# A hybrid GLA and HGRN2 layer on eight cores: keys of all four GLA heads while x arrives, squares summed on VectorE, weight pieces in a new order

## The chip, the cores and the metric

The kernel runs on the 8 cores of one Trainium2 chip. There is no traffic between cores: each core computes 64 of the 512 output rows, and reads all weights itself. The time of a run is the device time of the slowest core, in microseconds (us); the time of a kernel is the median of its runs.

## The reference, cut to what matters

```python
D_MODEL, SEQ, CHUNK = 2048, 512, 64          # one layer, batch 1
SPLIT_SIZES = (512, 512, 1024, 1024, 16, 1024, 1024, 1024, 1024)
#              gq   gk   gv    gg    glr hq    hf    hi    hg
h = rmsnorm(x, norm_w)
proj = h @ w_in
log_a = log_sigmoid(glr @ gla_w_up + gla_b_up) / 16
o_a = chunked_gated_linear_attention(gq, gk, gv, log_a, scale)       # 4 GLA heads, keys 128, values 256
o_a = head_rmsnorm(o_a, gla_norm_w) * silu(gg)
f = lb + (1 - lb) * sigmoid(hf)                                      # 8 HGRN2 heads, 128 and 128
o_b = chunked_gated_linear_attention(hq, 1 - f, hi, log(f), scale)
o_b = head_rmsnorm(o_b, hgrn_norm_w) * silu(hg)
out = rmsnorm(x + concat(o_a, o_b) @ w_out, final_norm_w)
```

S_t = diag(exp(log_g_t)) S_{t-1} + k_t v_t^T and o_t = S_t^T (scale * q_t): every output row needs the keys and decays of all rows before it. All is float32.

## The kernel before

**Work of one core.** A core holds its own 64 rows and, reversed, all earlier rows, 512 in all, transposed in `h` (model columns on the partitions, 16 blocks k of 128). It computes the keys and decays of all 512 rows for every head, but queries and gates of its own 64 rows only. Each float32 operand is split into a high part, made by ScalarE (a copy to a rounded type), and a low part, made by VectorE (the difference), and a product is three (keys) or two (own columns) passes of TensorE.

**The stream.** SyncE (SP) issues one list of transfers, `STREAM`, of 512 KB each, and TensorE, ScalarE and VectorE walk through the same list. `("x", i)` are the eight pieces of x. `("K", h, half)` is half of the key weights of one head (heads 0 to 3 GLA, 4 to 11 HGRN2), 24 matmuls of 512 columns in `key_product` for heads 2 to 11 and in `first_keys` for heads 0 and 1. `("C", g, q)` is one eighth of a group of 512 own columns (`C_GROUPS`: three groups of queries, four of gates), 4 matmuls in `own_product`. `("H", i)` are x again in rows, `("V", g, i)` the value weights, `("O", b, half)` the output projection. After its place n in the list, each engine runs the functions that its `todo` has at n (`at(n, f, ...)`), so a function's place is written out by hand: `LAST_X` is the place of the last piece of the x stage, `GLA_POS` holds offsets from it, `HG_POS` and `LATE_POS` offsets from the head's second key piece. Inside an engine all is in order: what stands behind a waiting instruction waits too.

**Slots.** The raw weights go through 5 slots (`RAW`), the split ones through 5 (`SPL`): ScalarE may split piece w only when TensorE has finished piece w - 5 (`piece_done`).

**The x stage.** For each piece of x, ScalarE makes `h_hi` (two operations, L655) and a copy of the own columns (L657), VectorE makes `h_lo` (two operations, L893) and a copy (L896); ScalarE squares the piece (`square`, L677), and GpSimd adds the squares up in `sq_sum` (L351, L353). GpSimd then makes the masks and the identity. TensorE multiplies heads 0 and 1, behind each piece of x, into `kb[0]` and `kb[1]`.

**After it.** TensorE does `low_rank` (32 matmuls), then `sum_squares`; ScalarE turns the sum into `rs_bc` (`inverse_rms`, L685, L686). TensorE's `rs_columns` transposes it; VectorE's `rs_columns` copies it and makes `lr_t`, from which TensorE's `decay_inputs` makes the decay logits z of each GLA head. ScalarE's `gla_log` (three operations), VectorE's `gla_scan` (L956, L958, two scans), ScalarE's `decay` and VectorE's `past_keys` (L979) finish the head's keys. `head_keys` (L944) copies the products out of their bank, times `rs_bc`. `turn` transposes a group of own columns, `scores(g)` makes the scores of four heads from all this, and `mix`, `values` and `out_product` follow in the V and O part of the stream.

In the list of before, the x stage has 12 places (8 x, and both pieces of heads 0 and 1), the next stage 20 K pieces and 56 C pieces, the last 4 C after the last K. The queue of each engine holds only its own instructions; SP's transfers of raw weights wait for `lo_ok` of the piece five before.

The line that orders the engines in the stretch the change touches is TensorE's wait for a bank:

```python
if half == 0:
    pe.wait_ge(k_read, h - 1)        # key_product: the bank of head h - 2 has been read
```

Of the kernel before, what the change touches and what calls it, by code (L numbers as in the profile page):

```python
# [26 lines left out]
P = 128  # L27
# [4 lines left out]
KT = D // P  # L32
# [21 lines left out]

C_GROUPS = [(C_GQ, "q", 0), (C_GG, "gate", 0), (C_GG + 512, "gate", 4), (C_HQ, "q", 1), (C_HG, "gate", 8),
            (C_HQ + 512, "q", 2), (C_HG + 512, "gate", 12)]

# [4 lines left out]
def make_stream():  # L62


    cs = iter([("C", g, q) for g in range(len(C_GROUPS)) for q in range(8)])
    take = lambda n: [next(cs) for _ in range(n)]
    s = [("x", 0), ("K", 0, 0), ("K", 1, 0), ("x", 1), ("x", 2), ("x", 3), ("K", 0, 1), ("K", 1, 1)]
    s += [("x", i) for i in range(4, 8)] + take(5)
    for i, n in enumerate((2, 3, 3, 3, 3, 2, 3, 2, 3, 2, 3, 2, 3, 2, 3, 2, 2, 2, 2, 4)):
        s += [("K", 2 + i // 2, i % 2)] + take(n)  # L70
    s += [("H", 0), ("H", 1)]
    for i in range(8):
        if i:
            s += [("H", i + 1)] if i < 7 else []
        s += [("V", 0, 2 * i), ("V", 0, 2 * i + 1)]
    os = iter([("O", b, half) for first, end in ((0, 8), (8, 12), (12, 16)) for half in range(2)
               for b in range(first, end)])
# [16 lines left out]

LAST_X = AT[("x", 7)]
GLA_POS = [dict(keys=6, z=6, scan=6, decay=8, scale=9), dict(keys=6, z=7, scan=8, decay=10, scale=11),
           dict(keys=13, z=11, scan=12, decay=13, scale=15), dict(keys=21, z=15, scan=16, decay=18, scale=22)]
HG_POS = dict(keys=4, log_sig=5, sig=6, log=8, scan=10, decay=11, hg_keys=11, scale=14)
LATE_POS = {8: dict(hg_keys=15, scale=17),
            10: dict(hg_keys=13, scale=16),  # L100
# [3 lines left out]
def k_at(h):  # L104
    return AT[("K", h, 1)]


def c_at(g):
    return AT[("C", g, 7)]


# [6 lines left out]
def cut(n):  # L118

    return sum(p[0] != "H" for p in STREAM[:n + 1])  # L120
# [20 lines left out]
def hymba_kernel(nc, xs, ws, lrx, wup2, par_d, xo, fn, out):  # L141
    with ExitStack() as ctx:
# [80 lines left out]
        y_banks = [ab[0], ab[1], vb[0], vb[1]]  # L223
        c_banks = [cb, tb]
        turn_banks = [vb[1]] * 6 + [kb[0]]
        z_banks = [ab[1], vb[0], ab[0], ab[1]]
# [29 lines left out]
        def slot(n):  # L256
            return W_AT[n] % SPL
# [37 lines left out]
        def score_pos(g):  # L295

            if g == 0:
                n = LAST_X
                return dict(args=n + 18, exp=n + 19, scale=n + 23, scores=n + 27, own=n + 31, gap=1, step=1)
            if g == 1:  # L300
# [16 lines left out]
        @block.sync  # L317
        def _(sp):
            for n, piece in enumerate(STREAM):
                if piece[0] == "x":  # L320
# [25 lines left out]
        def _(pool):  # L346
            step = Steps(pool, p_step)
            for i in range(8):
                pool.wait_ge(sq_in, i + 1)
                if i == 0:  # L350
                    step(pool.tensor_copy(sq_sum[:, :], sq[:, 0, :]))  # L351
                else:
                    step(pool.tensor_tensor(sq_sum[:, :], sq_sum[:, :], sq[:, i % 2, :], ALU.add))  # L353
                pool.sem_inc(sq_added, 1)
            step(pool.memset(ident[:, :], 0.0))
# [31 lines left out]
        def _(pe):  # L387
# [14 lines left out]

            def first_keys(half):

                if half == 0:
                    for h in range(2):
                        n = AT[("K", h, half)]
                        pe.wait_ge(hi_ok, n + 1)
                        key_blocks(n, h, half, range(2), (0,))
                for i in range(4):  # L410
                    for h in range(2):
                        n = AT[("K", h, half)]
                        pe.wait_ge(lo_ok, cut(max(n, AT[("x", 4 * half + i)])))
                        begun = half == 0 and i == 0
                        mm = key_blocks(n, h, half, range(2 * i, 2 * i + 2), (1, 2) if begun else (0, 1, 2))
                        if i == 3:
                            mm.then_inc(piece_done, 1)
# [188 lines left out]

            at(AT[("K", 0, 0)], first_keys, 0)
            at(LAST_X, first_keys, 1)
# [5 lines left out]
            for g in range(len(C_GROUPS)):  # L614
                at(c_at(g) + 6, turn, g)
            for g in range(3):
# [5 lines left out]
            for n, piece in enumerate(STREAM):  # L622
                kind = piece[0]
                if kind in "CO" or kind == "K" and piece[1] >= 2:
                    pe.wait_ge(lo_ok, cut(n))
# [17 lines left out]
        def _(act):  # L643
# [166 lines left out]

            act.dma_start(par[:, :], par_d).then_inc(par_in, 16)
            act.preload_act_table_set(LNEXP)
# [22 lines left out]
            gates = [g for g, c in enumerate(C_GROUPS) if c[1] == "gate"]  # L835
            for g in range(len(C_GROUPS)):
                at(c_at(g) + 6, copy_own, g)
                if g in gates:
                    at(c_at(g) + 11, gate_log_sig, gates.index(g), g)
                    at(c_at(g) + 12, gate_exp, gates.index(g))  # L840
            for g in range(3):
# [39 lines left out]
        def _(dve):  # L881
# [47 lines left out]
            def rs_columns():  # L929
# [5 lines left out]
                    lr_ok, 1)  # L935

            def head_keys(h):

# [215 lines left out]
            gate_groups = [g for g, c in enumerate(C_GROUPS) if c[1] == "gate"]  # L1154
            for g in range(len(C_GROUPS)):
                at(c_at(g) + 9, own_columns, g)
                if g in gate_groups:
                    at(c_at(g) + 11, gate_log_sig, gate_groups.index(g))
                    at(c_at(g) + 13, gates, gate_groups.index(g), g)
            for g in range(3):  # L1160
# [98 lines left out]
```

## Time and profile before

| what | us |
|---|---|
| median of three runs (lowest, highest) | 435.42 (434.43, 435.81) |
| profiled execution: span of its slowest core, core 5 | 434.1 |
| spans of all cores in it | 428.3 to 434.1 |
| TensorE busy (matmul) | 378.8 |
| VectorE busy | 327.3 |
| ScalarE busy | 276.5 |
| GpSimd busy | 61.8 |

The profiled execution has no separate time beside its span; the span lies 0.3 us under the fastest of the three runs and 1.3 us under their median. All rows come from core 5 of that one execution. Times in them are us from the start of the span.

### The profile page before, as it was taken

The page shows a single profiled execution, that of the slowest core. Times are in us where ns is not written, and L with a number is a line of the kernel's source. Part 1 is how long each engine was busy: PE and PEld are TensorE (multiplying, and loading weights), DVE is VectorE, ACT ScalarE, POOL GpSimd, SP SyncE. Part 2 cuts the span into 40 slices and gives each one's busy share as a digit, 9 for nine tenths or more (in the row PEclk, how much of TensorE's full clock was granted, in tenths as well). Part 3 has the DMA queues.
Part 4 walks back from the last instruction along what each step waited for, and adds up shares of the span by engine and source line. Part 5 has one row for each costly group of instructions (what it writes and reads, how often), then busy time and mean ns, then how long its engine had stood idle before and what let it go on. Part 6 is the DMA issues. An engine that isn't in the chain of part 4 may idle for free.

```text
span 434.1 us, 5911 instructions; the slowest of 8 cores (428.3 to 434.1 us)
## 1 busy us (share of the span) xinstructions
PE 378.8 (87%) x2192; PEld 320.6 (74%) x2192; DVE 327.3 (75%) x453; ACT 276.5 (64%) x388; POOL 61.8 (14%) x51
## 2 busy tenths in 40 slices
PE   0846999899999999999999977788999999988792
PEld 0534666678898888888888877778999879878660
DVE  2899617999955898599578899996385957568784
ACT  3893127677465887777758687673265756457774
POOL 0488950000000000000000243540000000000000
PEclk9995999999999999999999999899999999989988
DMA  7980523667872687677544878568133685996942
GB/s 200 331 311 0 177 67 114 227 195 243 252 232 97 194 274 244 210 237 231 163 151 159 266 226 267 190 205 282 51 98 98 203 280 152 313 308 197 296 140 48
DMA packets 23724, 86.06 MB, mean 198 GB/s; under 512 B 2800, under 2 KB 2928, under 8 KB 23568
## 3 DMA queue, kind: packets, MB, share of 16 engines
q1 hardware_dynamic: 23472, 85.40, 61.5%
q10 hardware_dynamic: 224, 0.29, 0.4%
q8 instruction: 17, 0.28, 0.3%
q14 instruction: 11, 0.09, 0.1%
HBM read 85.16 MB, written 0.52 MB: 197 GB/s over the span
## 4 chain that ended last, share of the span: by engine, by line
PE 62%; DVE 22%; DMA 7%; ACT 5%; issue 3%; SPq 1%; DVEq 0%; ACTq 0%
PE kb L394 26%; DVE w_split L904 9%; PE ab L524 8%; PE cb L426 5%; PE tb L426 4%; DMA raw<-ws 4%; DMA x_raw<-xs 3%; PE kb L586 3%; PE vb L541 2%; DVE h L893 2%; ACT w_split L672 2%; PE ab L497 2%; PE vb L502 1%; DVE mixed_in L1085 1%; DVE h_own L896 1%
## 5 line engine op out<-in xcount | busy, mean ns | idle before, releaser
L904 DVE TENSOR_TENSOR w_split<-raw,w_split 128x1024 fp32r<-128x1024 f32 x144 | 180.3, 1274 | 37.1 <-ACT w_split L672 31.1
L672 ACT ACTIVATE w_split<-raw 128x1024 fp32r<-128x1024 f32 x144 | 147.5, 1049 | 40.2 <-PE kb L394 30.8
L394 PE MATMUL kb<-h,w_split 128*128 128x512 f32 x576 | 141.1, 401 | 25.4 <-DVE h_own L896 12.1
L394 PEld LDWEIGHTS kb<-h,w_split 128*128 128x128 f32 x576 | 110.1, 193 | 53.3 <-DVE h_own L896 13.8
L524 PE MATMUL ab<-mixer,r_hi 128*128 128x256 f32 x384 | 72.8, 288 | 0.0
L524 PEld LDWEIGHTS ab<-mixer,r_hi 128*128 128x128 f32 x384 | 61.5, 195 | 0.8
L524 PE MATMUL ab<-mixer,r_lo 128*128 128x256 f32 x192 | 54.8, 286 | 0.0
L383 POOL TENSOR_TENSOR r_lo<-raw,r_hi 128x1024 fp32r<-128x1024 f32 x7 | 22.1, 3153 | 204.6 <-ACT r_hi L666 204.6
L780 ACT ACTIVATE mixed_in<-ab,par 128x256 fp32r<-128x256 f32 x48 | 22.6, 472 | 36.0 <-PE ab L524 35.9
L524 PEld LDWEIGHTS ab<-mixer,r_lo 128*128 128x128 f32 x192 | 37.5, 195 | 0.0
L1085 DVE SCALAR_TENSOR_TENSOR mixed_in<-ab,par,mixed_in 128x256 fp32r<-128x256 f32 x48 | 23.0, 481 | 15.2 <-ACT mixed_in L780 14.2
L426 PE MATMUL cb<-w_split,h_own 128*128 128x512 f32 x128 | 32.2, 395 | 0.0
L546 PE MATMUL vb<-w_split,mixed_in 128*128 128x256 f32 x128 | 19.0, 292 | 11.2 <-DVE mixed_in L1085 11.2
L426 PEld LDWEIGHTS cb<-w_split,h_own 128*128 128x128 f32 x128 | 23.8, 188 | 5.3 <-issue 0.5
L546 PEld LDWEIGHTS vb<-w_split,mixed_in 128*128 128x128 f32 x128 | 16.9, 196 | 12.6 <-DVE mixed_in L1085 12.6
L541 PE MATMUL vb<-w_split,mixed_in 128*128 128x256 f32 x128 | 21.3, 289 | 5.1 <-DVE mixed_in L1085 4.1
L426 PE MATMUL tb<-w_split,h_own 128*128 128x512 f32 x96 | 23.9, 391 | 0.0
L541 PEld LDWEIGHTS vb<-w_split,mixed_in 128*128 128x128 f32 x128 | 17.5, 191 | 6.5 <-DVE mixed_in L1085 5.2
L586 PE MATMUL kb<-w_split,mixed 128*128 128x512 f32 x64 | 18.0, 428 | 4.8 <-DVEq L1124 3.8
L893 DVE SCALAR_TENSOR_TENSOR h<-x_raw,par,h 128x512 fp32r<-128x512 f32 x16 | 19.8, 1279 | 2.8 <-ACT h_own L657 2.8
L426 PEld LDWEIGHTS tb<-w_split,h_own 128*128 128x128 f32 x96 | 17.9, 188 | 3.6
L353 POOL TENSOR_TENSOR sq_sum<-sq_sum,sq 128x1024 f32<-128x1024 f32 x7 | 19.5, 2784 | 4.0 <-ACT sq L677 3.1
(176 smaller groups left out, 411.2 us busy)
## 6 DMA issues: line engine op xcount, KB each, us to landing
raw<-ws SPq DMA_DIRECT2D x144, 512.0 KB, 4.8
x_raw<-xs SPq DMA_DIRECT2D x8, 512.0 KB, 13.4
raw<-xs SPq DMA_DIRECT2D x8, 512.0 KB, 4.8
x_res<-xo SPq DMA_DIRECT2D x1, 512.0 KB, 7.7
fnb<-fn SPq DMA_DIRECT2D x1, 512.0 KB, 9.6
out<-y_fin SPq DMA_DIRECT2D x1, 256.0 KB, 3.0
out<-y_fin ACTq DMA_DIRECT2D x1, 256.0 KB, 3.8
lr_raw<-lrx SPq DMA_DIRECT2D x1, 128.0 KB, 13.6
```

Source lines behind the costliest of these rows:

```text
L383: pool.tensor_tensor(r_lo[:, :, c], src, r_hi[:, :, c], ALU.subtract).then_inc(r_ok, 1)
L394: mm = pe.matmul(bank[:, :], a[:, s, cs], b[:, k, :], start=(k == 0 and j == 0), stop=(k == KT - 1 and j == 2))
L426: mm = pe.matmul(c_banks[g % 2][:, :], h_own[:, k, :], w[:, s, cs], start=(k == 0 and j == 0), stop=(k == KT - 1 and j == 1))
L524: mm = pe.matmul(ab[i % 2][:, 0:GC], r[:, j, bs], mixer[:, g, j, a, :], start=(j == 0 and m == 0), stop=(j == JT - 1 and m == 2))
L541: mm = pe.matmul(to.rearrange("p (m d) -> p m d", m=2), mixed_in[:, i % 2, h, :], w_split[:, slot(n), :, at + h * P:at + (h + 1) * P], sta ...
L546: mm = pe.matmul(to, mixed_in[:, i % 2, h, :], w[:, slot(n), h * 256:(h + 1) * 256], start=(b == 0 and c == 0 and j == 0), stop=(b == KT - ...
L586: mm = pe.matmul(out_banks[2 * half + c][:, :], mixed[:, b, :], w[:, slot(n), c * 512:(c + 1) * 512], start=(b == 0 and j == 0), stop=(b = ...
L672: act.activation(w_hi[:, w % SPL, :], raw[:, r % RAW, :], ACT.Copy).then_inc(hi_ok, 1)
L780: act.activation(mixed_in[:, i % 2, :, 0:OWN], ab[i % 2][:, 0:GC].rearrange("p (h t) -> p h t", h=HEADS), ACT.Copy, scale=par[:, b:b + 1]) ...
L893: mm = dve.scalar_tensor_tensor(out=h_lo[:, k, :], in0=src, scalar=par[:, k:k + 1], in1=h_hi[:, k, :], op0=ALU.mult, op1=ALU.subtract)
L904: dve.tensor_tensor(w_lo[:, w % SPL, :], raw[:, r % RAW, :], w_hi[:, w % SPL, :], ALU.subtract).then_inc(lo_ok, 1)
L1085: dve.scalar_tensor_tensor(out=mixed_in[:, i % 2, :, OWN:], in0=ab[i % 2][:, 0:GC].rearrange("p (h t) -> p h t", h=HEADS), scalar=par[:, b ...
```

## The change

The keys of all four GLA heads are computed behind each piece of x, from weight pieces of a new kind: a `C` group `FIRST`, whose piece i holds the rows of x piece i for all four heads (512 columns), 24 matmuls. They use the banks `kb[0]`, `kb[1]`, `cb` and `tb`. The additions of the squares go from GpSimd to VectorE; GpSimd begins with the masks. `sum_squares` stands ahead of `low_rank`. The parameters' transfer goes from ScalarE's queue to the head of SP's. After the x stage the list has 16 K pieces, with 2 and then 15 times 3 C pieces ahead of them, and the last 9 C pieces behind the last K. The second gate group and the second query group of `C_GROUPS` change places, and many hand-written places move.

```diff
+C_GROUPS = [(C_GQ, "q", 0), (C_GG, "gate", 0), (C_HQ, "q", 1), (C_GG + 512, "gate", 4), (C_HG, "gate", 8),
+            (C_HQ + 512, "q", 2), (C_HG + 512, "gate", 12), (C_GK, "keys", 0)]
+OWN_GROUPS = len(C_GROUPS) - 1
+FIRST = OWN_GROUPS
...
-    s = [("x", 0), ("K", 0, 0), ("K", 1, 0), ("x", 1), ("x", 2), ("x", 3), ("K", 0, 1), ("K", 1, 1)]
-    s += [("x", i) for i in range(4, 8)] + take(5)
-    for i, n in enumerate((2, 3, 3, 3, 3, 2, 3, 2, 3, 2, 3, 2, 3, 2, 3, 2, 2, 2, 2, 4)):
-        s += [("K", 2 + i // 2, i % 2)] + take(n)
+    s = []
+    for i in range(8):
+        s += [("x", i), ("C", FIRST, i)]
+    for i in range(16):
+        s += take(2 if i == 0 else 3) + [("K", GLA_H + i // 2, i % 2)]
+    s += list(cs)
...
-LAST_X = AT[("x", 7)]
-GLA_POS = [dict(keys=6, z=6, scan=6, decay=8, scale=9), dict(keys=6, z=7, scan=8, decay=10, scale=11),
-           dict(keys=13, z=11, scan=12, decay=13, scale=15), dict(keys=21, z=15, scan=16, decay=18, scale=22)]
+LAST_X = AT[("C", FIRST, 7)]
+GLA_POS = [dict(keys=3, z=6, scan=6, decay=8, scale=9), dict(keys=3, z=7, scan=8, decay=10, scale=11),
+           dict(keys=3, z=9, scan=10, decay=12, scale=14), dict(keys=3, z=12, scan=13, decay=15, scale=17)]
-LATE_POS = {8: dict(hg_keys=15, scale=17),
+LATE_POS = {4: dict(keys=6, log_sig=9, sig=10, log=12, scan=15, decay=16, hg_keys=21, scale=23),
+            5: dict(log_sig=9, sig=10, log=12, scan=14, decay=15, hg_keys=16, scale=18),
+            6: dict(keys=7, log_sig=8, sig=9, log=10, scan=12, decay=13, hg_keys=14, scale=16),
+            8: dict(hg_keys=15, scale=17),
...
+def turn_at(g):
+
+    return c_at(g) + (3 if g in (1, 3) else 0)
...
+        k_banks = [kb[0], kb[1], cb, tb] + [kb[h % 2] for h in range(4, 12)]
...
-                return dict(args=n + 18, exp=n + 19, scale=n + 23, scores=n + 27, own=n + 31, gap=1, step=1)
+                return dict(args=n + 18, exp=n + 19, scale=n + 22, scores=n + 26, own=n + 30, gap=1, step=1)
...
+            sp.dma_start(par[:, :], par_d).then_inc(par_in, 16)
...
-            for i in range(8):
-                pool.wait_ge(sq_in, i + 1)
-                if i == 0:
-                    step(pool.tensor_copy(sq_sum[:, :], sq[:, 0, :]))
-                else:
-                    step(pool.tensor_tensor(sq_sum[:, :], sq_sum[:, :], sq[:, i % 2, :], ALU.add))
-                pool.sem_inc(sq_added, 1)
...
+            def first_keys(n, q):
+
+                s = slot(n)
+
+                def products(passes):
+                    for h in range(HEADS):
+                        for kk in range(2):
+                            k, c = 2 * q + kk, kk * 512 + h * P
+                            for j in passes:
+                                a, b = ((w_hi, h_hi), (w_hi, h_lo), (w_lo, h_hi))[j]
+                                mm = pe.matmul(k_banks[h][:, :], a[:, s, c:c + P], b[:, k, :],
+                                               start=(k == 0 and j == 0), stop=(k == KT - 1 and j == 2))
+                    return mm
+
+                if q == 0:
+                    pe.wait_ge(hi_ok, n + 1)
+                    products((0,))
+                pe.wait_ge(lo_ok, cut(n))
+                products((1, 2) if q == 0 else (0, 1, 2)).then_inc(piece_done, 1)
...
-                if q == 0 and g >= 2:
-                    pe.wait_ge(c_read, g - 1)
+                if q == 0:
+                    if g >= 2:
+                        pe.wait_ge(c_read, g - 1)
+                    else:
+                        pe.wait_ge(k_read, g + 3)
...
+            at(LAST_X, sum_squares)
             at(LAST_X, low_rank)
-            at(LAST_X, sum_squares)
             at(LAST_X + 3, rs_columns)
             at(LAST_X + 5, decay_inputs, range(3))
...
-            act.dma_start(par[:, :], par_d).then_inc(par_in, 16)
...
-                at(AT[("x", min(i + 1, 7))], square, i)
-            at(LAST_X + 5, inverse_rms)
+                at(AT[("C", FIRST, i)], square, i)
+            at(LAST_X + 3, inverse_rms)
...
+            def add_squares(i):
+                dve.wait_ge(sq_in, i + 1)
+                if i == 0:
+                    step(dve.tensor_copy(sq_sum[:, :], sq[:, 0, :]))
+                else:
+                    step(dve.tensor_tensor(sq_sum[:, :], sq_sum[:, :], sq[:, i % 2, :], ALU.add))
+                dve.sem_inc(sq_added, 1)
...
-                step(dve.tensor_tensor(to, kb[h % 2][:, :], rs_bc[:, :], ALU.mult))
+                step(dve.tensor_tensor(to, k_banks[h][:, :], rs_bc[:, :], ALU.mult))
...
+            for i in range(8):
+                at(AT[("C", FIRST, i)] + 1, add_squares, i)
             at(LAST_X, low_rank_weights)
-            at(LAST_X + 5, rs_columns)
+            at(LAST_X + 4, rs_columns)
```

## Rows read from the trace of the kernel before

**Rows 1.** The page: busy time, TensorE and its granted clock in 40 slices, one transfer.
```profile
PE 378.8 (87%) x2192; PEld 320.6 (74%) x2192; DVE 327.3 (75%) x453; ACT 276.5 (64%) x388; POOL 61.8 (14%) x51
...
PE   0846999899999999999999977788999999988792
...
PEclk9995999999999999999999999899999999989988
...
par<-par_d ACTq DMA_DIRECT2D x1, 26.0 KB, 6.5
```

**Rows 2.** Busy time by stage: start:end, length, engines (xcount), clock, DMA share, GB/s.
```profile
10.45:59.60 49.15, 37.00 (x133) 25.22 (x134) 38.15 (x33) 26.89 (x38) 38.13 (x39) 0.90 0.59 197
59.60:121.40 61.80, 58.95 (x256) 45.71 (x255) 52.39 (x85) 40.47 (x53) 1.39 (x1) 1.00 0.60 192
121.40:243.70 122.30, 122.30 (x670) 103.40 (x670) 95.04 (x142) 87.20 (x121) 0.00 (x0) 1.00 0.63 201
243.70:296.00 52.30, 41.55 (x308) 39.51 (x307) 48.69 (x66) 39.88 (x58) 22.07 (x7) 0.97 0.72 229
296.00:434.00 138.00, 119.03 (x828) 106.74 (x828) 90.56 (x123) 78.08 (x115) 0.00 (x0) 0.97 0.59 188
```

**Rows 3.** Timeline of the x stage: start, duration in us, engine, line, operation.
```profile
10.45 5.26 PE L394 MATMUL kb<-h,w_split 128*128 128x512 f32 x12 [10.45 <-ACT w_split L672]
...
10.63 0.23 DVE L896 CAST h_own<-h 128x128 fp32r<-128x128 f32 x1
...
13.90 1.42 DVE L893 SCALAR_TENSOR_TENSOR h<-x_raw,par,h 128x512 fp32r<-128x512 f32 x2 [0.77 <-ACT h_own L657]
...
28.09 3.11 POOL L353 TENSOR_TENSOR sq_sum<-sq_sum,sq 128x1024 f32<-128x1024 f32 x1 [0.18 <-POOL sq_sum L353]
...
28.92 5.59 DVE L893 SCALAR_TENSOR_TENSOR h<-x_raw,par,h 128x512 fp32r<-128x512 f32 x2
...
36.86 13.63 PE L394 MATMUL kb<-h,w_split 128*128 128x512 f32 x48 [9.27 <-DVE h_own L896]
...
44.15 3.80 DVE L904 TENSOR_TENSOR w_split<-raw,w_split 128x1024 fp32r<-128x1024 f32 x3
...
50.33 0.40 PE L451 MATMUL ab<-h,lrw 128*32 128x512 f32 x1
```

**Rows 4.** The chain that ended last, in order of time: start, us, engine, tile, line.
```profile
57.87 1.72 PE vb L460 x4
...
119.67 0.84 PE vb L444 x8
...
134.00 2.72 PE cb L426 x12
136.72 5.44 PE kb L394 x24
```

**Rows 5.** Timeline of TensorE after the x stage.
```profile
62.19 0.60 PE L467 MATMUL vb<-ident,rs_bc 128*128 128x128 f32 x4
...
64.56 1.12 PE L476 MATMUL ab<-lr_t,wup 32*128 32x512 f32 x2
```

**Rows 6.** Timeline of ScalarE in the same stretch.
```profile
65.72 0.69 ACT L698 ACTIVATE z_abs<-ab,par 128x512 f32<-128x512 f32 x1 [3.68 <-PE ab L476]
```

**Rows 7.** Timeline of VectorE in the same stretch.
```profile
64.87 0.67 DVE L944 TENSOR_TENSOR keys<-kb,rs_bc 128x512 f32<-128x512 f32 x1
...
67.85 0.75 DVE L956 TENSOR_SCALAR t<-ab,par 128x512 f32<-128x512 f32 x1 [1.40 <-ACT z_abs L700]
...
71.15 2.36 DVE L904 TENSOR_TENSOR w_split<-raw,w_split 128x1024 fp32r<-128x1024 f32 x2
73.43 0.74 DVE L956 TENSOR_SCALAR t<-vb,par 128x512 f32<-128x512 f32 x1
...
76.47 1.23 DVE L904 TENSOR_TENSOR w_split<-raw,w_split 128x1024 fp32r<-128x1024 f32 x1
77.61 0.62 DVE L979 TENSOR_TENSOR keys<-keys,cum 128x447 f32<-128x447 f32 x1
```

More of the change, by code:

```diff
@@ L52 @@
 PARTS = 3
-C_GROUPS = [(C_GQ, "q", 0), (C_GG, "gate", 0), (C_GG + 512, "gate", 4), (C_HQ, "q", 1), (C_HG, "gate", 8),
-            (C_HQ + 512, "q", 2), (C_HG + 512, "gate", 12)]
+C_GROUPS = [(C_GQ, "q", 0), (C_GG, "gate", 0), (C_HQ, "q", 1), (C_GG + 512, "gate", 4), (C_HG, "gate", 8),
+            (C_HQ + 512, "q", 2), (C_HG + 512, "gate", 12), (C_GK, "keys", 0)]
+OWN_GROUPS = len(C_GROUPS) - 1
+FIRST = OWN_GROUPS
 PAR_NW, PAR_BUP, PAR_ON, PAR_L0, PAR_L1, PAR_END = 0, 16, 20, 36, 44, 52
 def make_stream():
-    cs = iter([("C", g, q) for g in range(len(C_GROUPS)) for q in range(8)])
+    cs = iter([("C", g, q) for g in range(OWN_GROUPS) for q in range(8)])
     take = lambda n: [next(cs) for _ in range(n)]
-    s = [("x", 0), ("K", 0, 0), ("K", 1, 0), ("x", 1), ("x", 2), ("x", 3), ("K", 0, 1), ("K", 1, 1)]
-    s += [("x", i) for i in range(4, 8)] + take(5)
-    for i, n in enumerate((2, 3, 3, 3, 3, 2, 3, 2, 3, 2, 3, 2, 3, 2, 3, 2, 2, 2, 2, 4)):
-        s += [("K", 2 + i // 2, i % 2)] + take(n)
+    s = []
[4 more added lines that the diff above has]
+    s += list(cs)
     s += [("H", 0), ("H", 1)]
@@ L104, in k_at @@
 def k_at(h):
-    return AT[("K", h, 1)]
+    return AT[("K", h, 1)] if h >= GLA_H else LAST_X
 def c_at(g):
     return AT[("C", g, 7)]
+def turn_at(g):
+    return c_at(g) + (3 if g in (1, 3) else 0)
 def pos(h, what):
@@ L401, in key_product @@
                 key_blocks(n, h, half, range(8)).then_inc(piece_done, 1)
[L403 to L417, printed above, removed]
+            def first_keys(n, q):
[14 more added lines that the diff above has]
+                products((1, 2) if q == 0 else (0, 1, 2)).then_inc(piece_done, 1)
             def own_product(n, g, q):
                 s = slot(n)
-                if q == 0 and g >= 2:
-                    pe.wait_ge(c_read, g - 1)
+                if q == 0:
[3 more added lines that the diff above has]
+                        pe.wait_ge(k_read, g + 3)
                 for kk in range(2):
@@ L605, in at @@
                 todo.setdefault(n, []).append((f, a))
-            at(AT[("K", 0, 0)], first_keys, 0)
-            at(LAST_X, first_keys, 1)
+            at(LAST_X, sum_squares)
             at(LAST_X, low_rank)
-            at(LAST_X, sum_squares)
             at(LAST_X + 3, rs_columns)
@@ L613, in _ @@
             at(pos(0, "scan") + 2, decay_inputs, range(3, 4))
-            for g in range(len(C_GROUPS)):
-                at(c_at(g) + 6, turn, g)
+            for g in range(OWN_GROUPS):
+                at(turn_at(g) + 6, turn, g)
             for g in range(3):
@@ L623, in _ @@
                 kind = piece[0]
-                if kind in "CO" or kind == "K" and piece[1] >= 2:
+                if kind == "C" and piece[1] == FIRST:
+                    first_keys(n, piece[2])
+                elif kind in "COK":
                     pe.wait_ge(lo_ok, cut(n))
@@ L835, in _ @@
             gates = [g for g, c in enumerate(C_GROUPS) if c[1] == "gate"]
-            for g in range(len(C_GROUPS)):
+            for g in range(OWN_GROUPS):
                 at(c_at(g) + 6, copy_own, g)
                 if g in gates:
-                    at(c_at(g) + 11, gate_log_sig, gates.index(g), g)
-                    at(c_at(g) + 12, gate_exp, gates.index(g))
+                    at(turn_at(g) + 11, gate_log_sig, gates.index(g), g)
+                    at(turn_at(g) + 12, gate_exp, gates.index(g))
             for g in range(3):
@@ L1154, in _ @@
             gate_groups = [g for g, c in enumerate(C_GROUPS) if c[1] == "gate"]
-            for g in range(len(C_GROUPS)):
-                at(c_at(g) + 9, own_columns, g)
+            for g in range(OWN_GROUPS):
+                at(turn_at(g) + 9, own_columns, g)
                 if g in gate_groups:
-                    at(c_at(g) + 11, gate_log_sig, gate_groups.index(g))
-                    at(c_at(g) + 13, gates, gate_groups.index(g), g)
+                    at(turn_at(g) + 11, gate_log_sig, gate_groups.index(g))
+                    at(turn_at(g) + 13, gates, gate_groups.index(g), g)
             for g in range(3):
```

## The prediction

> **What bounds the kernel now.** I read the page first [rows 1]: TensorE is busy for 378.8 of 434.1 us, VectorE 327.3. So the share alone says "TensorE"; the slices say where not: the first fifth and the middle. The windows by stage [rows 2] show four different limits. Up to 59.6 us (the x stage, `low_rank` and `sum_squares`) TensorE is busy 37.0 of 49.2 us. From there to the first `scores` at 121.4 us it works 59.0 of 61.8 with VectorE at 52.4: nearly balanced. From 121.4 to the last K product at 243.7 TensorE has no idle time at all: here only less work for it, or work moved elsewhere, gains. From 243.7 to 296 VectorE is busy 48.7 of 52.3 us, TensorE 41.6: VectorE is the limit. Behind 296 the change touches nothing but the moment it starts.
>
> In the x stage the timeline [rows 3] shows why TensorE idles. Two L893 take 1.42 us, and 5.59 us while GpSimd's L353 (up to 3.11 us each) runs; the low parts come late and TensorE stands 9.3 us before 36.86. After that idle the slices of the granted clock fall to 5 tenths, the 1.2 GHz level [rows 1], and the 48 products take 13.6 us, against 24 in 5.44 us, 10.9 us for 48, in a full-speed stretch [rows 4].
>
> **The x stage after.** TensorE's products in it grow from 96 to 192, and K pieces after it fall from 20 to 16. A K piece is 5.44 us [rows 4], so 4 x 5.44 = 21.8 us of TensorE work move to the front. Total work is the same.
> Is there data? ScalarE was busy 26.9 of 49.2 us in this stage [rows 2] and gets some seven splits more, at 1.1 us: 34, still under TensorE's 43.5. VectorE needs 1.42 + 0.23 [rows 3], 1.14 for the split (two in 2.36 [rows 7]) and as much again for the added square, about 4.3 us with the small waits. That is GpSimd's work taken over: 8 x 1.2 = 9.2 us on VectorE, against the lost stretches such as 5.59 instead of 1.42; both lie under TensorE's 5.44 per pair. DMA moves 16 pieces and, at the 197 GB/s mean of a stage in which it is idle 41% [rows 2], reaches about 330 when busy: 1.6 us a piece, 3.2 a pair. So TensorE bounds the stage. If the cover goes and VectorE's pair costs 5.44 or more, each 0.1 us above costs 0.8 in the sum.
> The masks move from behind the squares into this stage. Bounds from rows: three splits under the masks take 3.80 us, 1.27 each against 1.18 [rows 3, 7], so 0.1 each; L893 under L353 shows the other end, 4 us. I take the small one since these mask operations are the same.
> There is a rule that speaks against this: the Trainium skill, "SBUF — State Buffer", section "SBUF: two separate sides", has VectorE and GpSimd share one port pair as an exclusive lock, held for a whole instruction when VectorE reads two SBUF inputs and GpSimd reads SBUF. By it each mask operation can stop a split outright, as each added square did. The trace of the masks shows 0.1 us per split, because they are short; by the rule, as an estimate, the early pairs would lose about a split's length each, and the slack of 1.1 us per pair would hide that too.
> The parameters' transfer took 6.5 us beside the first x piece [rows 1]; put ahead of it, it could gain some tenths or delay x by the 0.4 us of one issue. I start TensorE at 11.0 instead of 10.45. The first 12 products ran at half speed (5.26 us, 0.44 each [rows 3]); so piece 0 is 5.3 + 12 x 0.227 = 8.0, ending at 19.0, and seven more at 5.44 end at 57.1. `sum_squares` 1.7 [rows 4]: 58.8. `low_rank`, from 50.3 to 57.9 before [rows 3, 4], less waits 7.4: 66.2. Before, this mark was 59.6, with 21.8 us less done: a gain of 15.2 us here.
>
> **What is given back behind it.** I walk the list with VectorE one split per 1.14, a GLA scan 3.04 (73.43 to 76.47 [rows 7]), past keys 0.54, a head's keys 0.85, and TensorE 0.907 per C piece (2.72 for three [rows 4]); head keys and past keys from their rows with the small wait behind each [rows 7].
> `rs_bc` is ready at 60.2, the four head keys at 63.7, under `low_rank`. But TensorE's `rs_columns` stands behind K(4,0) at place 3: two C and that K end at 73.5. VectorE, which has split place 4, stands in its `rs_columns` from 65 to 74, and behind it the split of place 5. `lr_t` is done 1.5 us after the transposes begin (62.19 to 63.7 [rows 5, 7]), 75.0; split 5 at 76.2; TensorE, out of work at 74.7, idles 1.5. Place 5 ends at 77.1, z of head 0 reaches ScalarE 1.1 later (64.6 to 65.7 [rows 5, 6]), VectorE's scan begins 2.1 after that (67.85 [rows 7]), at 80.3, and split 7, which is K(4,1), begins 3.3 later (71.15), at 83.6, done 84.8. TensorE has three z (2.8, from 64.56) and place 6 until 80.8: it idles 4.0. Before, K(2,0) with its 5.44 us lay under just this chain; that cover is gone.
> K(4,1) ends at 90.3. VectorE until split 11: four splits, two scans, one past keys = 11.2, 96.0. TensorE has 3 C and the fourth z, 3.6, to 93.9: idle 2.1. K(5,0) ends at 101.5. VectorE: four splits, two past keys, one head's keys, a scan, `bounds` 1.2 = 10.8, 106.8; TensorE has 2.7: idle 2.6. From there VectorE's list (twelve splits and the pair operations, some 25 us) and TensorE's (K(5,1), nine C, two K, one `turn` 0.84 [rows 4], 25.4) run even; `scores(0)` starts at 132.2 instead of 121.4. Then 10 K and 36 C are left, before 14 and 35: 20.9 us less. So of 15.2 us 10.1 are left: 20.9 - 10.8.
>
> **The middle.** Before, 122.3 us from the scores to the last K. After, four K (21.8) and four C (3.6) fewer: 96.9, last K at 229.1, 14.6 us earlier. Per K and three C, TensorE has 8.2 us, and with its share of turns and scores some 9.5. VectorE had 95.0 us of work in 122.3, 78% [rows 2]; less eight splits of 1.14 it has 86 in 96.9, 89%, or 8.4 per K and three C. I take 2 us of new waits for that, and for the granted clock falling after the 4.0 us idle; bounds: nothing, and 6 us.
>
> **The end of the list.** Nine C pieces instead of four follow the last K, so the V stage begins with five more splits for VectorE, the limit there: 5 x 1.14 = 5.7. The stage's 52.3 become 58.0, ending at 229.1 + 58.0 + 2 = 289 against 296: 7 us earlier. If VectorE weren't the limit there, TensorE's five C cost 4.5 and part of its 10.8 us of idle time vanishes: that is the lower bound, 10 us more gain. The swap of two `C_GROUPS`, `turn_at` and the new `LATE_POS` are costed at nothing: same operations, several places ahead of their readers; if a cover is missed, a wait like the 2 to 4 us above results.
>
> Sum against the profiled execution: 434.1 - 7 = 427.1; the median of the runs is 1.3 above the span, so 428.4.
>
> **Rivals.**
> 1. More gain: the waits after the x stage (10.2 us idle by the walk) and VectorE's bound in the V stage turn out smaller, since ScalarE and VectorE run ahead by five slots. For it: before, idle from 59.6 to 121.4 was 2.9 us. Against: the order of `rs_columns` behind K(4,0). Price: 5 to 12 us more gain, 416 to 423.
> 2. The front gain is eaten later: ScalarE (39.9 busy of 52.3 in the V stage [rows 2], five splits and head work more) or VectorE add 4 to 6 us after 229. Time 432 to 435.
> 3. Slower: VectorE becomes the limit from place 27 to 63. At nine groups of a K and three C, 9.5 us each for TensorE, the whole gain of 7 is gone when VectorE needs more than 10.3 per group, waits included, where I count 8.4; at 11 it would be 435.4 + 9 x 0.7 = 442. For it: 52.4 of 61.8 in the stage before, in-order waits on `log_ok` and `exp_ok`. Against: no idle time of TensorE at 78% in the middle now, and 11% still free.
> 4. The change doesn't do its work: each pair waits for VectorE or for the clock, which stays at 1.2 GHz, in the x stage. At 5.3 us per 12 products all eight pairs would cost 84 instead of 43.5, far slower; one or two pairs more at half speed cost 5 us each and give 433 to 438. Against: TensorE has no gap from piece 1 on.
>
> **How the numbers follow.** Forecast (424 to 431.5) 0.5; rival 1, 0.2; rival 2, 0.13; rival 3, 0.1; rival 4, 0.07. A difference under 0.3% (1.3 us) can't be told from none. Faster: 0.5 + 0.2 + 0.09 of rival 2 + 0.02 of rival 4 = 0.81; same: 0.04 + 0.02 = 0.06; slower 0.13. The range takes rivals 1 and 2 nearly whole: 417 to 435. The likeliest case's own range is 424 to 431.5.
>
> **What would show it.** In the changed profile: L353 gone and L893 at 0.75 us each; TensorE busy from 17 to 57 us with 8 x 24 products and a granted clock of 1.0; `sum_squares` near 57; VectorE waiting some 8 us for the transposes near 65 to 74; TensorE idle 3 to 5 us ahead of K(4,1); `scores(0)` near 132, last K near 229 to 231, the first eight V blocks done near 289. Wrong it would be if the products of the x stage end after 62, if TensorE shows idle time of more than 6 us between the two scores, or if the V stage isn't VectorE's.

## The result: 447.74 us, 2.8% slower than before

| | before | after |
|---|---|---|
| median, us (lowest, highest) | 435.02 (434.43, 435.81) | 447.74 (446.79, 449.86) |
| profiled execution, span of its slowest core | 434.1 | 444.5 (device time 446.79) |

The ratio is 1.0279, with a 95% interval of 1.0246 to 1.0313. The forecast was 428.4 with a range of 417 to 435; rival 3, at 442, came nearest. In some executions the cores of one die show a lower granted clock and the time is longer; times, medians and ratios here are of the undisturbed executions alone.

The page after, busy time and the slices, against [rows 1]: TensorE is 9 us busier with the same 2192 matmuls, and its granted clock (PEclk) is below 9 tenths in seven slices instead of five, the lowest (5) now behind the x stage and not in it.
```profile
PE 387.8 (87%) x2192; PEld 325.2 (73%) x2192; DVE 319.3 (72%) x461; ACT 275.8 (62%) x388; POOL 38.5 (9%) x43
...
PE   1999998698999499989999978698999989978782
...
PEclk9999999598999979989999998999999999999988
```

The windows by stage of the kernel after (columns as in [rows 2]): x stage to the end of `low_rank`, then to `scores(0)`, to the last K, to the first `mix`, to `scores(2)`, to the end.
```profile
9.70:64.90 55.20, 55.20 (x229) 42.16 (x230) 39.20 (x48) 31.97 (x45) 7.85 (x11) 1.00 0.63 201
64.90:134.50 69.60, 62.63 (x246) 47.05 (x244) 51.77 (x84) 42.69 (x56) 1.38 (x1) 0.90 0.55 166
134.50:246.30 111.80, 102.62 (x558) 85.10 (x558) 82.03 (x128) 74.17 (x105) 0.00 (x0) 0.95 0.59 182
246.30:259.00 12.70, 10.36 (x46) 7.11 (x44) 10.86 (x13) 10.28 (x13) 0.10 (x1) 1.00 0.86 279
259.00:317.40 58.40, 49.36 (x372) 47.81 (x372) 48.00 (x69) 38.26 (x57) 21.67 (x7) 0.94 0.79 239
317.40:444.00 126.60, 107.62 (x749) 95.93 (x748) 84.91 (x114) 74.43 (x109) 0.00 (x0) 0.98 0.61 187
```
TensorE has no idle time in the first stage. Between the scores and the last K, where it had none before [rows 2], it now has 9.2 us, and what it does there runs partly at half speed (clock 0.95). The same marks on the two slowest cores:

| stretch | before | after | difference | forecast |
|---|---|---|---|---|
| start to `scores(0)` | 121.4 | 134.5 | +13.1 | +10.8 |
| `scores(0)` to last K | 122.3 | 111.8 | -10.5 | -23.4 |
| last K to first `mix` | 3.5 | 12.7 | +9.2 | +5.7 with the next |
| first `mix` to `scores(2)` | 59.0 | 58.4 | -0.6 | |
| `scores(2)` to the end of TensorE | 119.9 | 119.2 | -0.7 | 0 |

The span was forecast at 427.1 and is 444.5. Of these 17.4 us, 12.9 lie between `scores(0)` and the last K, 2.9 in the two stretches behind it and 2.3 ahead of `scores(0)`; the end gives 0.7 back. The other 1.9 us of the median's miss are outside the stretches: it lies 3.2 us above this span, where 1.3 were taken over from the kernel before.

TensorE's timeline of the kernel after (start, duration, engine, line, operation, and in brackets the idle time before it) shows the stretch that was walked:
```profile
66.57 5.61 PE L401 MATMUL kb<-h,w_split 128*128 128x512 f32 x24
72.01 0.60 PE L481 MATMUL vb<-ident,rs_bc 128*128 128x128 f32 x4
...
74.82 1.20 PE L440 MATMUL cb<-w_split,h_own 128*128 128x512 f32 x4 [1.29 <-DVE w_split L917]
75.95 1.12 PE L490 MATMUL ab<-lr_t,wup 32*128 32x512 f32 x2
...
83.57 8.58 PE L401 MATMUL kb<-h,w_split 128*128 128x512 f32 x24 [3.39 <-DVE w_split L917]
...
106.55 7.35 PE L401 MATMUL kb<-h,w_split 128*128 128x512 f32 x24 [1.72 <-DVE w_split L917]
...
134.46 3.50 PE L511 MATMUL ab<-q_dec,keys 128*64 128x64 f32 x32
```
K(4,1) starts at 83.6, 1.2 us from the forecast of 84.8. What the walk left out is that two K products behind idle time run partly at 1.2 GHz: they take 8.6 and 7.4 us, where the undisturbed ones of this view show 5.6, and the granted clock is 0.64 from 83.6 to 92.0 and 0.76 from 106.55 to 113.7.

And the middle, the same view:
```profile
146.87 2.88 PE L440 MATMUL cb<-w_split,h_own 128*128 128x512 f32 x12
155.65 1.94 PE L458 MATMUL vb<-fold,c_out 128*128 128x64 f32 x8 [5.89 <-DVEq L1084]
157.34 7.63 PE L401 MATMUL kb<-h,w_split 128*128 128x512 f32 x24
...
193.67 1.20 PE L440 MATMUL cb<-w_split,h_own 128*128 128x512 f32 x4 [1.47 <-DVE w_split L917]
195.61 7.30 PE L401 MATMUL kb<-h,w_split 128*128 128x512 f32 x24 [0.75 <-DVE w_split L917]
```
The transposes of group 1 (`turn`, place 30) wait 5.9 us for `own_scores`, which VectorE ends at place 32. Two later splits come late as well. VectorE's timeline in front of that wait:
```profile
134.12 1.23 DVE L917 TENSOR_TENSOR w_split<-raw,w_split 128x1024 fp32r<-128x1024 f32 x1 [0.53 <-ACT w_split L686]
143.21 1.23 DVE L917 TENSOR_TENSOR w_split<-raw,w_split 128x1024 fp32r<-128x1024 f32 x1 [7.86 <-ACT w_split L686]
```
It stands still for nearly all of `scores(0)`, since ScalarE does:
```profile
141.41 0.82 ACT L736 ACTIVATE keys<-logit,oml,noml 128x512 f32<-128x512 f32 x1 [7.32 <-PE vb L519]
```
That is `hg_keys` of head 4 at place 28, which needs the buffer `keys` that the scores read.

### The profile page after: what moved, and what is told of

The parts are those of the page before. It is cut to its first block, busy times and chain, and to the rows that moved or that the text cites. A ratio compares the mean times of both kernels' runs of the same rounds, so it can differ in the third digit from the quotient of the medians.

```text
span 444.5 us, 5912 instructions; the slowest of 8 cores (438.9 to 444.5 us)
## 1 busy us (share of the span) xinstructions
PE 387.8 (87%) x2192; PEld 325.2 (73%) x2192; DVE 319.3 (72%) x461; ACT 275.8 (62%) x388; POOL 38.5 (9%) x43
## 4 chain that ended last, share of the span: by engine, by line
PE 49%; DVE 25%; DMA 10%; ACT 8%; issue 7%; DVEq 0%; SPq 0%; ACTq 0%
DVE w_split L917 12%; PE kb L401 11%; DMA raw<-ws 8%; PE ab L538 8%; PE kb L420 5%; ACT w_split L686 4%; PE cb L440 3%; PE cb L420 3%; PE tb L420 3%; PE vb L555 2%; PE kb L600 2%; PE ab L511 2%; DMA raw<-xs 1%; DVE cum L971 1%; PE vb L516 1%
## 5 line engine op out<-in xcount | busy, mean ns | idle before, releaser
L401 PE MATMUL kb<-h,w_split 128*128 128x512 f32 x384 | 98.8, 417 | 7.3 <-DVE w_split L917 7.2
L401 PEld LDWEIGHTS kb<-h,w_split 128*128 128x128 f32 x384 | 77.1, 203 | 27.1 <-DVE w_split L917 10.3
L440 PE MATMUL cb<-w_split,h_own 128*128 128x512 f32 x128 | 33.9, 403 | 3.8 <-DVE w_split L917 3.8
L420 PE MATMUL kb<-h,w_split 128*128 128x512 f32 x96 | 24.9, 409 | 9.7 <-ACT w_split L686 9.7
L1106 DVE SCALAR_TENSOR_TENSOR mixed_in<-ab,par,mixed_in 128x256 fp32r<-128x256 f32 x48 | 22.9, 480 | 14.4 <-ACT mixed_in L794 13.5
L440 PEld LDWEIGHTS cb<-w_split,h_own 128*128 128x128 f32 x128 | 23.1, 188 | 12.3 <-DVE w_split L917 6.4
L420 PEld LDWEIGHTS kb<-h,w_split 128*128 128x128 f32 x96 | 19.0, 199 | 13.8 <-ACT w_split L686 9.7
L560 PEld LDWEIGHTS vb<-w_split,mixed_in 128*128 128x128 f32 x128 | 17.2, 199 | 10.5 <-DVE mixed_in L1106 10.5
```

The costliest lines, as they stand in the source:

```text
L401: mm = pe.matmul(bank[:, :], a[:, s, cs], b[:, k, :], start=(k == 0 and j == 0), stop=(k == KT - 1 and j == 2))
L420: mm = pe.matmul(k_banks[h][:, :], a[:, s, c:c + P], b[:, k, :], start=(k == 0 and j == 0), stop=(k == KT - 1 and j == 2))
L440: mm = pe.matmul(c_banks[g % 2][:, :], h_own[:, k, :], w[:, s, cs], start=(k == 0 and j == 0), stop=(k == KT - 1 and j == 1))
L560: mm = pe.matmul(to, mixed_in[:, i % 2, h, :], w[:, slot(n), h * 256:(h + 1) * 256], start=(b == 0 and c == 0 and j == 0), stop=(b == KT - ...
L1106: dve.scalar_tensor_tensor(out=mixed_in[:, i % 2, :, OWN:], in0=ab[i % 2][:, 0:GC].rearrange("p (h t) -> p h t", h=HEADS), scalar=par[:, b ...
```

## The experiments

Fifteen kernels, each with its forecasts and its result. The places are those of the code; times "per stretch" are medians over the eight cores of the profiled execution, read from TensorE's timelines. TensorE's own work between `scores(0)` and the last K, at full clock and without waits, is 96.9 us in the changed order (the 122.3 us of before less four K and four C pieces) and 101.4 where five more own pieces, the C pieces, stand in it.

| kernel | time | ratio to before (95%) | `scores(0)` at | to last K | to `mix` |
|---|---|---|---|---|---|
| before | 435.0 | | 119.9 | 122.3 | 3.5 |
| after | 447.7 | 1.028 (1.025 to 1.031) | 133.8 | 111.6 | 12.5 |
| turn1_late | 445.2 | 1.023 (1.021 to 1.026) | 133.7 | 108.2 | 12.9 |
| keys4_late | 447.2 | 1.027 (1.023 to 1.030) | 132.8 | 110.6 | 12.9 |
| both_late | 446.2 | 1.026 (1.024 to 1.028) | 133.9 | 109.2 | 12.8 |
| rs_early | 443.7 | 1.020 (1.016 to 1.024) | 128.5 | 112.4 | 12.5 |
| tail4 | 439.9 | 1.009 (1.007 to 1.012) | 133.2 | 112.2 | 4.8 |
| combo | 434.4 | 0.997 (0.994 to 0.999) | 127.8 | 111.5 | 4.8 |
| half_split | 435.5 | 0.999 (0.997 to 1.001) | 129.3 | 104.4 | 11.5 |
| half_turn | 433.3 | 0.995 (0.993 to 0.997) | 129.7 | 102.3 | 11.4 |
| half_combo | 423.6 | 0.972 (0.969 to 0.975) | 122.7 | 106.4 | 4.4 |
| spl4 | 456.7 | 1.052 (1.046 to 1.057) | 135.2 | 115.3 | 13.4 |
| sq_spl4 | 437.8 | 1.005 (1.004 to 1.007) | 114.9 | 125.3 | 6.3 |
| **sq_only** | **428.0** | 0.982 (0.981 to 0.984) | 111.6 | 122.2 | 3.5 |
| sq_plus | 429.1 | 0.987 (0.984 to 0.989) | 114.3 | 122.2 | 3.5 |
| sq_par | 427.6 | 0.982 (0.980 to 0.985) | 111.6 | 122.2 | 3.5 |
| pool_sq | 449.6, one run | | 135.1 | 111.5 | 12.6 |

**The single waits of the middle.**
```diff
-    return c_at(g) + (3 if g in (1, 3) else 0)
+    return c_at(g) + {1: 7, 3: 3}.get(g, 0)          # turn1_late, both_late
-LATE_POS = {4: dict(keys=6, ..., hg_keys=21, scale=23), 5: dict(..., hg_keys=16, ...),
-            6: dict(keys=7, log_sig=8, sig=9, ..., scale=16),
+LATE_POS = {4: dict(keys=6, ..., hg_keys=24, scale=25), 5: dict(..., hg_keys=17, ...),
+            6: dict(keys=9, log_sig=10, sig=11, ..., scale=17),   # keys4_late, both_late
```


> The changed kernel with the second group's transposes (turn, own columns and gate work of group 1) four places later, at place 34 instead of 30 behind LAST_X. Changed kernel: 447.7 us; there TensorE stands 5.9 us before these transposes, behind own_scores, and the K product behind them takes 7.6 instead of 5.4 us. Theory A (places written for another rhythm: TensorE waits at place 30 for what VectorE makes at place 32): 4 to 9 us less, 439 to 444. Theory B (ScalarE's and VectorE's backlog from the 7 to 8 us they stood still during scores(0) sets the pace whatever the place): the wait only moves to the next split, 0 to 2 us less. Theory C (VectorE's throughput is the limit): no change.

> The changed kernel with ScalarE's hg_keys of head 4 at place 31 instead of 28 (and the places of heads 5 and 6 that depend on it one or two later). It waits there for scores(0), which TensorE has at place 26, and stood 7.3 us, with VectorE 7.9 us behind it. Theory A (turn alone costs): no more than 1 us. Theory B (the standstill of ScalarE costs both engines their lead of pieces, which is what TensorE then waits for): 4 to 8 us less, 440 to 444. Theory C (throughput): no change.

> Both moves together. Theories A and B add where the two waits are separate: 7 to 13 us less, 435 to 441; if the one hides the other, the larger of the two alone. Theory C: no change; then VectorE shows 90% busy or more between the two scores, with TensorE idle behind splits.

The late transposes give 3.4 us in the stretch and 2.5 in the total, below theory A's range; the stretch is the surer number, as the intervals of the two totals overlap a little. The late `hg_keys` gives 1.0 and no change that its interval can tell, so the standstill of ScalarE, long as it is in the trace (7.3 us), is not what costs most. Together they give no more than the first alone. In both_late VectorE is busy 5.5 of the 7 us from 134 to 141, most of `scores(0)`, and then waits 4.5 us for ScalarE, which waits 4.2 us for a slot that TensorE frees: a longer lead is not to be had with five slots. So theory A holds for a small part, and theory B's 4 to 8 us did not come.

**The chain behind the x stage.**
```diff
-            at(LAST_X + 3, rs_columns)
-            at(LAST_X + 5, decay_inputs, range(3))
+            at(LAST_X + 1, rs_columns)
+            at(LAST_X + 2, decay_inputs, range(3))
...
-            at(LAST_X + 4, rs_columns)               # VectorE
+            at(LAST_X + 3.5, rs_columns)
```


> The changed kernel with TensorE's transposes of rs_bc behind the first own piece (place 1 instead of 3) and three z products at place 2 instead of 5, so that K(4,0) lies over the chain of ScalarE and VectorE that makes the first scan. In the changed kernel TensorE stands 1.3 + 3.4 us ahead of K(4,1), which then runs at half speed (8.6 us instead of 5.4), and VectorE stands 8.8 us for the transposes. If the chain behind K(4,0) is what costs: scores(0) 5 to 9 us earlier than 134.5, and the whole 3 to 9 us less, 439 to 445. If VectorE's list of splits and scans sets that stretch: scores(0) at most 2 us earlier, the total unchanged.

`scores(0)` is 5.3 us earlier and the total 4.1: the uncovered chain is real, and most of its gain is kept.

**VectorE's work.** Left out: half of the low part of each own-column piece.
```diff
-                dve.tensor_tensor(w_lo[:, w % SPL, :], raw[:, r % RAW, :], w_hi[:, w % SPL, :],
+                e = PIECE // 2 if piece[0] == "C" and piece[1] < OWN_GROUPS else PIECE
+                dve.tensor_tensor(w_lo[:, w % SPL, 0:e], raw[:, r % RAW, 0:e], w_hi[:, w % SPL, 0:e],
```


> The changed kernel, which leaves out half of the low part of each own-column piece: VectorE's split of a C piece behind the x stage covers 512 of 1024 columns (about 0.6 instead of 1.14 us), so that the own columns are computed with stale low parts; all else is as in the changed kernel. Theory D (VectorE, which stands still during the scores, can't make a K and three C pieces with their head work in the 8.2 us that TensorE has for them, so TensorE waits for splits): scores(0) to scores(1) 57 to 62 us instead of 68, last K 8 to 14 us earlier, and the total 430 to 437. Theories A and B (waits at single places set the loss, VectorE has room): the path of waits is only shortened a little, total 442 to 446.

> The changed kernel with the halved low parts of the own pieces (left out as in the run half_split) and the transposes of group 1 four places later. From scores(0) to the last K the changed kernel takes 112 us, the sum of TensorE's work is 97; the late transposes alone gave 3.4 to 4, the halved splits alone 7.4. If these are two separate causes the stretch is 100 to 102 us and the total 431 to 434 (435.9 with halved splits alone). If they are one cause, VectorE being behind: 104 us and 435 to 436.

half_split takes 12.3 us less in the total with TensorE's work untouched: 4.5 before `scores(0)`, 7.2 to the last K, 1.1 from there to the first `mix`. The 27 own pieces of the middle had some 27 x 0.57 = 15 us of VectorE's time taken away, and half of that came back as time. In half_split the transposes still wait (TensorE's timeline):
```profile
151.08 1.84 PE L458 MATMUL vb<-fold,c_out 128*128 128x64 f32 x8 [4.44 <-DVEq L1085]
152.68 8.21 PE L401 MATMUL kb<-h,w_split 128*128 128x512 f32 x24
```
With both edits the stretch is 102.3 against 96.9 of work: two causes, whose gains nearly add (3.4 and 7.2 alone, 9.3 together). Part of the 7.2 is the wait of the same transposes, 4.4 us in half_split and 5.9 in the changed kernel.

**The tail.**
```diff
-        s += take(2 if i == 0 else 3) + [("K", GLA_H + i // 2, i % 2)]
+        s += take((2, 3, 3, 3, 3, 3, 3, 4, 3, 4, 3, 4, 4, 3, 4, 3)[i]) + [("K", GLA_H + i // 2, i % 2)]
```


> The changed kernel with four own pieces behind the last K, as before the change, instead of nine; the five others stand one each between later K pieces. In the changed kernel 12.6 us lie between the last K and the first mix, before it were 3.5. If this run of own pieces costs (VectorE's 1.14 us a split against 0.9 of TensorE, and only five raw slots against transfers of 6 us): last K to mix 4 to 6 us, the last K 5 to 8 us later, total 1 to 5 us less, 443 to 447. If VectorE's work is simply the same wherever the pieces stand: no change in the total (447 to 448).

7.8 us less, more than either theory gave. Behind the last K 7.7 us go, and the middle, with five own pieces more, grows by only 0.6: TensorE does them in the time in which it waited. SyncE's timeline shows what the long run of own pieces does to the transfers of x for the V stage; after:
```profile
250.19 1.47 SPq L353 DMA_DIRECT2D raw<-xs  x2
```
and in tail4:
```profile
240.81 1.47 SPq L353 DMA_DIRECT2D raw<-xs  x2
```
After, they are issued 3.9 us behind the last K and the first conversion waits 1.8 us for its data at 256.2; in tail4 they are issued 5.9 us ahead of the end of the last K. In a run of own pieces the five raw slots turn in the time of five splits, 5 x 1.14 = 5.7 us, and the transfer issued at 250.19 had its data at 256.2, 6.0 us later. How much of the gain is these transfers and how much VectorE's five splits, no run separates.

**All repairs.**

> The changed kernel with three repairs together: transposes of rs_bc at place 1 and z at place 2, the transposes of group 1 four places later, four own pieces behind the last K. If the three causes are separate, their gains add: 3.2 + 2.5 + what the spread of the own pieces gives, 436 to 442. If VectorE's work behind the x stage is what remains, the sum is smaller: 442 to 445.

> The three repairs of the run combo (434.5 us) with the halved low parts of the own pieces besides, left out again. If VectorE's time per piece is what remains of the loss behind the x stage, 8 to 12 us less than combo, 422 to 427, with scores(0) to last K near the 101.4 us of TensorE's work. If waits of another kind remain: 427 to 432.

combo is 13.3 us under the changed kernel, against 14.4 for the sum of the three (2.5 + 4.1 + 7.8), and just ahead of the kernel before, but 6.4 behind sq_only, which has none of the new order; and between the scores and the last K it still takes 10 us more than its work. half_combo, which leaves out what half_split does, takes 5 more than its work and ends at 423.6, 10.8 under combo.

**Slots.** RAW, SPL = 5, 4 in the changed kernel and in sq_only.

> The changed kernel with 4 instead of 5 slots for split weights (as deep a lead of ScalarE and VectorE as TensorE allows). If that lead is what limits the middle of the changed kernel, where both engines stand behind slots and TensorE then waits for splits, scores(0) to last K grows from 112 by 8 us or more and the total to 458 to 470. If the lead is ample and only places and work count: 448 to 453.

> The kernel before with the squares on VectorE (428.0 us) and 4 instead of 5 slots for split weights. There a K piece comes with 2.2 own pieces instead of 2.7, and TensorE has no idle time between scores(0) and the last K. If that order of the stream keeps more slack, the same loss of a slot costs less here than in the changed kernel: 1 to 8 us, 429 to 436, against 10 or more there. If the slots matter alike in both, the same cost.

spl4 is 9.0 us above the changed kernel (10 by its ratio), between its two forecasts, with less than half of the 8 us that were to show in the middle if the lead limits; sq_spl4 is 9.8 above sq_only, 1.8 over the range for the case of more slack. The middle grows by 3.7 and 3.0 us. The slots matter about alike in both, so the forecast that the new order lives closer to them fell.

**Parts of the change alone.** sq_only is the kernel before with `add_squares(i)` on VectorE at `AT[("x", i)] + 1`, and GpSimd's loop taken out. sq_par moves the parameters to SP besides; sq_plus also puts `sum_squares` ahead of `low_rank`, `rs_columns` at 1 and 3.5 and z at 3. pool_sq is the changed kernel with GpSimd's loop put back.

> The kernel before with one part of the change alone: the squares are added on VectorE (at the place behind the next piece of x), GpSimd begins with the masks; stream, places and queues as before. If GpSimd's additions held VectorE up in the x stage (two L893 in 5.6 us instead of 1.4, TensorE idle 9.3 us behind them) and the stage behind 59.6 us is TensorE's, the gain at sum_squares is kept to the end: sum_squares some 8 to 11 us earlier than 57.9 and the total 427 to 431 instead of 435.0. Rival: as with the whole change the gain is given back behind it (ScalarE's and VectorE's chain of the first decays, the V stage): 432 to 436.

> The kernel before with squares on VectorE and three more small parts of the change: the parameters first on SP's queue, sum_squares ahead of low_rank, and the transposes of rs_bc and the z products two places earlier, so that a K product covers the first scan. The first product starts 0.7 us earlier as in the changed kernel (9.7 against 10.4), and up to 2.9 us of TensorE's idle time between 60 and 100 us go: 424.5 to 427.5. If the stretch behind is set by VectorE's list instead: 427 to 428.5.

> The kernel before with squares on VectorE (428.0 us) and the parameters first on SP's queue, alone. If their early arrival is kept, the first product is at 9.7 instead of 10.4 and the total 427 to 427.7; if the second piece of weights sets the start anyhow, 428 to 428.5.

> The changed kernel with one part undone: the squares are added on GpSimd again, ahead of the masks. If the gain of the x stage rests on VectorE being free of GpSimd's additions, the products of the x stage end at 60 to 68 us instead of 55.5 and the total is 3 to 10 us longer, 450 to 457. If TensorE's 5.4 us a pair cover the blocked stretches of VectorE (three us each), there is no change: 55 to 57, 447 to 449.

sq_only: 7.5 us less than before. `sum_squares` moves from 56.1 to 48.2 on the median core, and each later mark keeps that distance. VectorE's timeline in its x stage:
```profile
20.06 1.22 DVE L935 TENSOR_TENSOR sq_sum<-sq_sum,sq 128x1024 f32<-128x1024 f32 x1
21.42 1.42 DVE L886 SCALAR_TENSOR_TENSOR h<-x_raw,par,h 128x512 fp32r<-128x512 f32 x2
```
An added square costs 1.2 us where it is, and two low parts are 1.42 again, against up to 5.59 in [rows 3]. sq_par changes nothing, so the earlier parameters have no worth there. sq_plus is 1.1 us slower than sq_only: `scores(0)` comes at 114.3 instead of 111.6, a miss whose cause wasn't followed up. pool_sq has one time, 449.6, the changed kernel's highest being 449.9, so its total can't be told from 447.7; its trace has `sum_squares` at 57.6 instead of 55.4. As far as one execution shows, TensorE's 5.4 us a pair cover most of what GpSimd's additions cost in the changed kernel, where the same additions cost the kernel before 7.5.

## Why the prediction was wrong

**What bounds the kernel before**: right. The x stage was VectorE's behind GpSimd, the middle TensorE's; sq_only shows both, as its gain of 7.9 us at `sum_squares` is kept nearly whole (7.5 in the total).

**The x stage**: right but for the size of one hidden term, the masks. The products end at 55.8 (forecast 57.1), with no idle time behind the first piece; `low_rank` ends at 64.9 (66.2). The split, square and x operations lie under TensorE as costed (the sum 8 x 1.2 in it is 9.6, not 9.2, which changes nothing). The parameters land early and the first product starts at 9.7, not 11.0. The masks cost VectorE more than forecast, but inside the slack. Its timeline of the second pair:
```profile
12.20 1.65 DVE L906 SCALAR_TENSOR_TENSOR h<-x_raw,par,h 128x512 fp32r<-128x512 f32 x2 [0.64 <-ACT h_own L671]
...
13.88 1.06 DVE L909 CAST h_own<-h 128x128 fp32r<-128x128 f32 x1
```
Undisturbed the two take 1.41 and 0.23 us, so this pair lost 1.07; the first lost 0.6 and the third 0.3. The prediction had taken the small bound, 0.1 us per operation. The Trainium skill, "SBUF — State Buffer", section "SBUF: two separate sides", has VectorE and GpSimd share one port pair as an exclusive lock. The trace agrees in kind, and the second pair's 1.07 us is near the split's length (1.14) that the prediction's estimate by that rule gave. TensorE has no idle time there, so nothing of it shows in the products.

**What is given back behind it**: the mechanism right, the clock left out of the walk. The idle times of the walk (1.5, 4.0, 2.1, 2.6) were 1.3, 3.4, none and 1.9; but K(4,1) and K(5,1) took 8.6 and 7.4 us, together 4.7 more than two undisturbed ones, and the granted clock had only a share in a term of 2 us in the middle. `scores(0)` came at 134.5 instead of 132.2. rs_early confirms the chain.

**The middle**: this is the step that failed. It read "I take 2 us of new waits for that", with VectorE at 89% and "8.4 per K and three C" against TensorE's 9.5. The runs put 14.9 there: 9.2 us of idle time, and 5.7 of products that ran partly at 1.2 GHz or started anew behind a wait. The 9.5 shared out the time of the scores, 6.9 us twice, as if VectorE could work in it; it did 0.84 us in the first and nothing in the second (before: 3.2 and 2.9). The windows of the kernel after, first score, between the scores, second score:
```profile
134.50:141.40 6.90, 6.90 (x90) 6.70 (x89) 0.84 (x1) 0.00 (x0) 0.00 (x0) 1.00 0.65 228
...
141.40:202.80 61.40, 53.29 (x220) 42.99 (x220) 49.00 (x82) 43.80 (x61) 0.00 (x0) 0.92 0.57 177
...
202.80:209.60 6.80, 6.80 (x89) 6.62 (x88) 0.00 (x0) 0.00 (x0) 0.00 (x0) 1.00 0.32 104
```
And the stretch between the scores of the kernel before:
```profile
128.30:208.30 80.00, 80.00 (x365) 66.38 (x364) 64.81 (x100) 59.31 (x80) 0.00 (x0) 1.00 0.65 208
```
The share of busy time doesn't tell the two apart: VectorE has 81% before, where TensorE never waits, and 80% after, where TensorE is idle for 8.1 us, more than the 6 that the prediction had named as a sign of being wrong. The work does. After, six K pieces, 15 C pieces and two turns are 6 x 5.44 + 15 x 0.907 + 2 x 0.84 = 47.9 us of TensorE's own, against 49.0 of VectorE's; before, it was 80.0 against 64.8. So VectorE, in order and coupled to ScalarE by the steps of each head, had nothing left to make up for a wait. Halving the own splits gave 7.2 us, so VectorE's time per piece is the larger cause. The amount alone is not the whole of it: in both_late VectorE works 4.4 us during the first scores and has 44.9 left between them, and the stretch still takes 58.8. The second cause is the wait of group 1's transposes, 3.4. That wait stood in the diff: place 30 against `own` at 30 to 32; I had costed `turn_at` at nothing by its kind instead of putting the two places side by side.

**The end of the list**: right that it costs, too small: 9.2 instead of 5.7. It was costed as five splits of VectorE. The trace shows besides a wait of 1.8 us for the transfers of x, issued from behind those splits. All of it lies ahead of the first `mix`; the stretch behind it kept its length, 58.4 us against 59.0.

**The rivals**: rival 3 named the mechanism, VectorE as the limit with its waits included, and put 9 x 1.5 = 13.5 us on the middle, where 14.9 were lost; that the whole came 5.7 us above its 442 is the tail and the front besides. Its chance of 0.1 rested on "no idle time of TensorE at 78%", which says nothing of 89%.

What stays open: 5 us between the scores and the last K, in half_turn and half_combo, that none of the edits took away. Between the scores of half_turn both other engines are well occupied:
```profile
136.70:190.50 53.80, 49.90 (x221) 39.51 (x222) 40.23 (x82) 43.81 (x61) 0.00 (x0) 1.00 0.63 190
```
TensorE is idle there for 3.9 us, always behind a split of VectorE's, VectorE waits 15.9 us for splits of ScalarE's (9.5 of them in one wait that begins in the first scores), and ScalarE has more work (43.8 us) than VectorE (40.2). Whether ScalarE's work or the order of the two engines' steps is what remains, no run shows: none took work from ScalarE, and more slots than five weren't tried.

## What to carry to other kernels

When work of the bounding engine moves to an earlier stage, redo the balance per piece of the stage it leaves: there the other engines' work per piece rises. Compare the two engines' work in the stretch, not the busy share of the second: 64.8 us against 80.0 cost nothing, 49.0 against 47.9 did, both at some 80% busy. Don't count as free for that engine the phases in which it waits for the bounding one. Undo a composite change part by part: here one part alone (the squares on VectorE) gave 7.5 us, and the other parts on top of it took 20.

## What the hardware showed unexpectedly

Idle time of TensorE can cost more than itself, also where it is short. In the kernel after, 3.4 us ahead of K(4,1) were followed by a product of 8.6 us instead of 5.6, at a granted clock of 0.64, and 1.7 us, behind a shorter wait, by one of 7.4, at 0.76. In the same trace 5.9 us of idle time cost 3.0 us more in the transposes (1.94 instead of 1.00) and the K product behind them (7.6). But the length of the idle time alone doesn't decide it: in half_combo 1.75 us were followed by a K product of 5.73 us at a granted clock of 1.00:
```profile
141.55 5.73 PE L401 MATMUL kb<-h,w_split 128*128 128x512 f32 x24 [1.75 <-DVE w_split L918]
```
What decides between the two was not tried.
